# Normalised rows, conv rows and states of a hybrid decoder layer turned by DMA or kept feature-major, instead of by TensorE transposes

## The diff under test

- `turn`: the rows of a tile (bf16, up to 128 x 1024) go from `xb` to `xT` in one DMA transpose from SBUF to SBUF, issued by SyncE right after the rows are written, in place of eight TensorE transposes and a ScalarE copy out of PSUM.
- Conv norm: gain and shift are applied by VectorE on token rows (from a broadcast copy of the conv norm's parameters), ScalarE applies silu to the rows, and a DMA transpose writes `cat`. Before, ScalarE normalised the rows, TensorE turned them, and four ScalarE operations applied gain, shift and silu.
- States: `sca` and `scb` are loaded from feature-major copies that the host prepares. The last conv rows and the new sample rows are stored feature-major, and the host turns them.
- The last tile's second half is shifted without a wait for the store of the first half. PSUM banks of the output projection and of the conv, and the steps of the schedule, move accordingly.

```diff
-        def turn(c, bk):
+        def turn(c):
             b, tok0, n, x_ = c["b"], c["tok0"], c["n"], c["xb"]
-
-            def pe(e):
-                ins = None
-                for k in range(KC):
-                    ins = e.transpose(out=psb[:, bk * 1024 + k * n: bk * 1024 + (k + 1) * n],
-                                      in_=xb[:n, x_, k * 128:(k + 1) * 128], identity=ident_bf[:n, :n])
-                return ins
-            P.op("pe", pe, reads=[("xb", x_), "ident_bf"], writes=pst(bk))
-            P.op("act", lambda e: e.activation(out=xT[b][:, :, tok0:tok0 + n],
-                                               in_=psb[:, bk * 1024: bk * 1024 + KC * n].rearrange("p (k n) -> p k n", k=KC),
-                                               func=AF.Identity), reads=pst(bk), writes=[("xT", b, tok0)])
+            P.op("sp", lambda e: e.dma_start_transpose(out=xT[b][:, :, tok0:tok0 + n], in_=xb[:n, x_, :]),
+                 reads=[("xb", x_)], writes=[("xT", b, tok0)], dma="tr%d" % x_)
...
-                        ln_shift(c, 1, h, h + 1)
-                        store_rows(dst[:, h * 512:(h + 1) * 512], ("y", b, t, h), c["s"], n, slice(h * 512, h * 512 + 512), "e%d" % h)
+                        co = slice(h * 512, h * 512 + 512)
+                        P.op("dve", lambda e, co=co: e.scalar_tensor_tensor(
+                            out=xq[:n, c["s"], co], in0=xq[:n, c["s"], co], scalar=mv[:n, c["sl"], 2:3], in1=lnb[:n, 1, co],
+                            op0=ALU.mult, op1=ALU.add), reads=[("xq", c["s"]), ("mv2", c["sl"]), ("lnb", 1)], writes=[("xqh", h)])
+                        P.op("sp", lambda e, co=co: e.dma_start(out=dst[:, co], in_=xq[:n, c["s"], co]), reads=[("xqh", h)],
+                             writes=[("y", b, t, h)], dma="yend%d" % h)
...
-                for c_ in turns.pop(pos, []):
-                    turn(c_, 2 * ((state["up"] + 1) % 2) + nturn % 2)
-                    nturn += 1
...
                         shift_bf(c)
+                        turn(c)
...
-                    return [one, two, three] + ([] if last else [four, lambda: turn(c, 4)])
+                    return [one, two, three] + ([] if last else [four])
                 one()
                 two()
                 three()
                 four()
-                if not last:
...
-            def norm(i):
+            def gain(i):
                 (t, tok0, n) = tl[i]
                 pb, sl = 4 + i % 2, i % 2
-                rstd_b(n, sl, mvc, "c")
-                P.op("act", lambda e: e.activation(out=xnc[:n, sl, :], in_=ps[:n, bank(pb)], func=AF.Identity,
-                                                   scale=mvc[:n, sl, 2:3], bias=mvc[:n, sl, 3:4]),
-                     reads=list(pst(pb)) + [("mv2c", sl), ("mv3c", sl)], writes=[("xnc", sl)])
-
-            def s2(i):
+                P.op("dve", lambda e: e.scalar_tensor_tensor(out=xnc[:n, sl, :], in0=ps[:n, bank(pb)], scalar=mvc[:n, sl, 0:1],
+                                                             in1=lnb[:n, 2, 0:DA], op0=ALU.subtract, op1=ALU.mult),
+                     reads=list(pst(pb)) + [("mvc", sl), ("lnb", 2)], writes=[("xnc", sl)])
+
+            def shift(i):
                 (t, tok0, n) = tl[i]
-                sl, pb2 = i % 2, 6 + i % 2
-
-                def pe2(e):
-                    ins = None
-                    for ch in range(4):
-                        ins = e.transpose(out=ps[:, pb2 * 512 + ch * n: pb2 * 512 + (ch + 1) * n],
-                                          in_=xnc[:n, sl, ch * 128:(ch + 1) * 128], identity=ident[:n, :n])
-                    return ins
-                P.op("pe", pe2, reads=[("xnc", sl), "ident"], writes=pst(pb2))
+                sl = i % 2
+                P.op("dve", lambda e: e.scalar_tensor_tensor(out=xnc[:n, sl, :], in0=xnc[:n, sl, :], scalar=mvc[:n, sl, 2:3],
+                                                             in1=lnb[:n, 2, DA:2 * DA], op0=ALU.mult, op1=ALU.add),
+                     reads=[("xnc", sl), ("mv2c", sl), ("lnb", 2)], writes=[("xnc", sl)])
 
             def silu(i):
                 (t, tok0, n) = tl[i]
-                pb2 = 6 + i % 2
-                for ch in range(4):
-                    P.op("act", lambda e, ch=ch: e.activation(
-                        out=cat[b][:, ch, tok0:tok0 + n], in_=ps[:, pb2 * 512 + ch * n: pb2 * 512 + (ch + 1) * n],
-                        func=AF.Silu, scale=cc(C_LG + ch), bias=cc(C_LB + ch)),
-                        reads=list(pst(pb2)) + ["cst"], writes=[("cat%d" % b, ch, tok0)])
+                sl, q = i % 2, i % 3
+                P.op("act", lambda e: e.activation(out=cs[:n, q, :], in_=xnc[:n, sl, :], func=AF.Silu),
+                     reads=[("xnc", sl)], writes=[("cs", q)])
+                P.op("sp", lambda e: e.dma_start_transpose(out=cat[b][:, 0:4, tok0:tok0 + n], in_=cs[:n, q, :]),
+                     reads=[("cs", q)], writes=[("cat%d" % b, ch, tok0) for ch in range(4)], dma="tc%d" % q)
 
             def within(i, f):
                 if 0 <= i < nt:
@@ -924,15 +906,15 @@
 
             def mk(i):
                 def step():
-                    within(i - 1, norm)
-                    within(i - 3, silu)
+                    within(i - 1, shift)
+                    within(i - 1, silu)
                     within(i, s1)
-                    within(i - 2, s2)
                     within(i, stats)
+                    within(i, gain)
                 return step
-            return [mk(i) for i in range(nt + 3)]
-
-        def s3_steps(b):
+            return [mk(i) for i in range(nt + 1)]
+
+        def s3_steps(b, yb):
...
+            def cast(i):
+                cast_rows(ctx[i])
+                turn(ctx[i])
+
+            return (nt, get, s3, head, tail, cast)
...
         def state_load():
-            for r in range(4):
-                m = 128 if r < 3 else 96
-                P.op("sp", lambda e, r=r, m=m: e.dma_start(out=sast[:m, r, :], in_=sca[r * 128: r * 128 + m, :]),
-                     writes=[("sast", r)], dma="sa%d" % r)
-            P.op("sp", lambda e: e.dma_start(out=sbst, in_=scb), writes=[("sbst",)], dma="sbld")
-            P.op("sp", lambda e: e.dma_start(out=nas3[:, 0:29, :], in_=sca3[:, 1:30, :]), dma="st_nas0")
-            P.op("sp", lambda e: e.dma_start(out=nbs3[:, 0:1, :], in_=scb3[:, 1:2, :]), dma="st_nbs0")
+            P.op("sp", lambda e: e.dma_start(out=sast, in_=scaT), writes=[("sast", 0)], dma="sald")
+            P.op("sp", lambda e: e.dma_start(out=CB[:, :, :], in_=scbT), writes=[("CB", 0)], dma="sbld")
+            P.op("sp", lambda e: e.dma_start(out=nas3, in_=sca3[:, 1:30, :]), dma="st_nas0")
+            P.op("sp", lambda e: e.dma_start(out=nbs3, in_=scb3[:, 1:2, :]), dma="st_nbs0")
 
         def state_steps():
             def mk(ch):
                 def step():
-                    pb = 6 + ch % 2
-
-                    def pe(e):
-                        ins = None
-                        for r in range(4):
-                            m = 128 if r < 3 else 96
-                            ins = e.transpose(out=ps[:, pb * 512 + r * 128: pb * 512 + r * 128 + m],
-                                              in_=sast[:m, r, ch * 128:(ch + 1) * 128], identity=ident[:m, :m])
-                        return ins
-                    P.op("pe", pe, reads=[("sast", r) for r in range(4)] + ["ident"], writes=pst(pb))
                     w30 = cst[:, C_WA + ch * KA:C_WA + ch * KA + 30].unsqueeze(1).to_broadcast([128, NS, 30])
                     P.op("dve", lambda e: e.tensor_tensor(
                         out=prod.rearrange("p (s j) -> p s j", j=30),
-                        in0=ps[:, pb * 512: pb * 512 + 480].rearrange("p (s j) -> p s j", j=30), in1=w30, op=ALU.mult),
-                        reads=list(pst(pb)) + ["cst"], writes=[("prod", 0)])
+                        in0=sast[:, ch, :].rearrange("p (s j) -> p s j", j=30), in1=w30, op=ALU.mult),
+                        reads=[("sast", 0), "cst"], writes=[("prod", 0)])
                     P.op("dve", lambda e: e.tensor_reduce(out=redS[:, ch, :], in_=prod.rearrange("p (s j) -> p s j", j=30),
                                                           axis=AX.X, op=ALU.add), reads=[("prod", 0)], writes=[("redS", ch)])
                 return step
-
-            def last():
-                def pe(e):
-                    ins = None
-                    for ch in range(4):
-                        ins = e.transpose(out=ps[:, 6 * 512 + ch * 32: 6 * 512 + (ch + 1) * 32],
-                                          in_=sbst[:, ch * 128:(ch + 1) * 128], identity=ident[:32, :32])
-                    return ins
-                P.op("pe", pe, reads=[("sbst",), "ident"], writes=pst(6))
-                P.op("act", lambda e: e.activation(out=CB[:, :, :], in_=ps[:, 6 * 512: 6 * 512 + 128].rearrange("p (c t) -> p c t", c=4),
-                                                   func=AF.Identity), reads=pst(6), writes=[("CB", 0)])
```

(97 more changed lines are left out.)

8 lines of the change are left out of this document (removed).

## What the kernel has to compute

```python
def layer_norm(x, g, b):
    mu = mean(x, -1); var = mean((x - mu) ** 2, -1)
    return (x - mu) * rsqrt(var + 1e-5) * g + b

def swiglu(x, w_gate, w_up, w_down):
    return (silu(x @ w_gate) * (x @ w_up)) @ w_down

def token_mixers(h, ctx_a, ctx_b, ...):
    z = h @ w_in + b_in                                  # 1024 -> 2560
    a_val, a_gate, g_b, g_c, b_val = split(z, 5, -1)     # 512 columns each
    u = a_val * sigmoid(a_gate)
    ua, new_ctx_a = causal_depthwise(ctx_a, u, w_dw_a)   # 31 taps; new_ctx = last 30 rows
    ua = silu(layer_norm(ua + b_dw_a, ln_conv_g, ln_conv_b))
    v = g_c * b_val
    vb, new_ctx_b = causal_depthwise(ctx_b, v, w_dw_b)   # 3 taps; new_ctx = last 2 rows
    return concatenate([ua, g_b * vb], -1) @ w_o + b_o, new_ctx_a, new_ctx_b

# a = 2 ** 0.25
x = layer_norm(a * x + 0.5 * swiglu(x, f1_wg, f1_wu, f1_wd), ln_f1_g, ln_f1_b)
m, new_a, new_b = token_mixers(x, ...)
x = layer_norm(a * x + m, ln_mix_g, ln_mix_b)
x = layer_norm(a * x + 0.5 * swiglu(x, f2_wg, f2_wu, f2_wd), ln_f2_g, ln_f2_b)
# prompt: 8 sequences of 2048 tokens, contexts of zeros
# sample: 128 sequences of one token, contexts state_conv_a (30 rows) and state_conv_b (2 rows)
# all inputs and outputs float32; D_MODEL 1024, D_FF 2816, conv groups of 512 channels
```

## The kernel as it stood

| | before |
|---|---|
| time, median of 3 | 1251.27 us (1250.05 to 1251.96) |
| the profiled execution's own time | 1253.8 us |
| its span on the slowest core (core 5) | 1252.3 us |
| spans of the eight cores | 1241.4 to 1252.3 us |
| DMA traffic of the core | 143.34 MB, mean 114 GB/s |
| mean granted TensorE clock, core 5 | 0.991 |

### Profiler output for the unedited kernel

How to read it: one execution, slowest core, us unless ns; L and a number is a source line. 1 busy time by engine, 2 the same in 40 slices (tenths; PEclk the granted TensorE clock), 3 DMA queues, 4 the chain that set the end, 5 groups by cost and what they waited for, 6 DMA issues and landing times.

```text
span 1252.3 us, 19152 instructions; the slowest of 8 cores (1241.4 to 1252.3 us)
## 1 busy us (share of the span) xinstructions
PE 1200.6 (96%) x7044; PEld 635.6 (51%) x7044; DVE 545.4 (44%) x860; ACT 236.5 (19%) x419; POOL 149.6 (12%) x217
## 2 busy tenths in 40 slices
PE   4999999999999999999899899999989999999996
PEld 1444444466666444445554454444434466666442
DVE  0121226632222575566477843882215532222475
ACT  0111110022111011222622235242100011121000
POOL 1111121100000011101110111102201100000011
PEclk9999999999999999999999999999999999999998
DMA  9699993368445135884766544658973264542131
GB/s 134 104 143 173 172 126 102 96 132 133 81 69 84 53 102 132 183 159 76 142 149 161 130 91 68 166 139 146 189 126 101 85 137 69 84 68 35 52 121 67
DMA packets 50780, 143.34 MB, mean 114 GB/s; under 512 B 5953, under 2 KB 10433, under 8 KB 50673
## 3 DMA queue, kind: packets, MB, share of 16 engines
q0 software_dynamic: 28560, 74.49, 39.0%
q1 hardware_dynamic: 22129, 67.63, 17.8%
HBM read 188.93 MB, written 28.64 MB: 174 GB/s over the span
## 4 chain that ended last, share of the span: by engine, by line
PE 84%; DVE 6%; DMA 5%; issue 2%; ACT 2%; POOL 1%; SPq 0%; DVEq 0%; ACTq 0%; POOLq 0%
PE ps L535 54%; PE ps L522 26%; PE ps L759 2%; DMA sb_RW<-wd 2%; DMA sb_xT<-xpT 2%; DVE sb_stt L458 1%; DVE sb_xq L447 1%; PE ps L508 1%; DMA sb_xq<-xk 1%; ACT sb_RW L916 1%; DVE sb_xq L473 1%; DVE sb_xq L452 1%; ACT sb_RH L896 0%; PE ps L878 0%; PE ps L907 0%
## 5 line engine op out<-in xcount | busy, mean ns | idle before, releaser
L535 PE MATMUL ps<-sb_xT,sb_ring 128*128 128x512 bf16 (+2 forms) x4320 | 775.0, 340 | 19.4 <-DMA sb_xT<-xpT 15.8
L535 PEld LDWEIGHTS ps<-sb_xT,sb_ring 128*128 128x128 bf16 x4320 | 422.0, 98 | 355.9 <-issue 35.9
L554 DVE TENSOR_TENSOR sb_RH<-sb_sg,ps 128x512 bf16<-128x512 f32 (+2 forms) x220 | 128.8, 585 | 483.8 <-ACT sb_sg L552 464.6
L522 PE MATMUL ps<-sb_RW,sb_RH 128*128 128x512 bf16 x1408 | 309.7, 382 | 4.6 <-DMA sb_RW<-wd 4.6
L522 PEld LDWEIGHTS ps<-sb_RW,sb_RH 128*128 128x128 bf16 x1408 | 138.0, 98 | 170.7 <-issue 10.0
L552 ACT ACTIVATE sb_sg<-ps 128x512 f32<-128x512 f32 (+2 forms) x220 | 113.0, 514 | 578.5 <-PE ps L535 567.7
L432 POOL TENSOR_TENSOR sb_mv<-sb_mv,sb_neghalf 128x1 f32<-128x1 f32 (+1 forms) x51 | 54.8, 1074 | 504.1 <-DVE sb_mv L430 504.1
L447 DVE SCALAR_TENSOR_TENSOR sb_xq<-sb_xq,ps 128x1024 f32<-128x1024 f32 (+2 forms) x52 | 62.3, 1197 | 108.5 <-PE ps L522 104.2
L374 POOL DMA_DIRECT2D sb_ring<-wgu x87 | 47.5, 546 | 438.6 <-PE ps L535 414.2
L480 DVE SCALAR_TENSOR_TENSOR sb_xq<-sb_xq,sb_mv,sb_lnb 128x1024 f32<-128x1024 f32 (+2 forms) x52 | 65.7, 1263 | 14.7 <-POOL sb_mv L432 7.5
L458 DVE BATCH_NORM_STATS2 sb_stt<-sb_xq 128x6 f32<-128x512 f32 (+1 forms) x102 | 65.7, 685 | 5.7 <-DVE sb_xq L447 0.5
(11 more groups left out here) (70 smaller groups left out, 305.3 us busy)
## 6 DMA issues: line engine op xcount, KB each, us to landing
sb_ring<-wgu POOLq DMA_DIRECT2D x87, 512.0 KB, 5.5
xk<-sb_xq SPq DMA_DIRECT2D x32, 512.0 KB, 3.8
sb_xq<-xk SPq DMA_DIRECT2D x32, 512.0 KB, 5.3
sb_RW<-wd POOLq DMA_DIRECT2D x22, 512.0 KB, 14.1
sb_RH<-uscr SPq DMA_DIRECT2D x32, 263.0 KB, 7.1
sb_xq<-xp SPq DMA_DIRECT2D x16, 512.0 KB, 4.7
sb_ring<-win POOLq DMA_DIRECT2D x16, 512.0 KB, 5.6
yp<-sb_xq SPq DMA_DIRECT2D x15, 512.0 KB, 2.9
```

What stands on the lines that cost most here:

```text
L522: ins = e.matmul(ps[:n, bank(yb + h)], lhsT=lhs(f), rhs=rhs(f, h), start=(f == 0), stop=(f == nk - 1))
L535: ins = e.matmul(ps[:, bk * 512: bk * 512 + n], lhsT=ring[:, slot, cw:cw + 128], rhs=xT[b][:, k, tok0:tok0 + n], start=(k == 0), stop=(k = ...
L554: P.op("dve", lambda e: e.tensor_tensor(out=hT[:, f, tok0:tok0 + n], in0=sg[:, p_, :n], in1=ps[:, bu * 512: bu * 512 + n], op=ALU.mult), r ...
```

## Timing with the edit

Run time went down by 0.65%.

The changed kernel takes 1243.19 us (median of 5 runs, 1241.63 to 1246.71) where the kernel before takes 1251.84 us: a ratio of 0.9935, with a 95% interval of 0.9915 to 0.9955. That is faster by 8.6 us, where 44 us were forecast.

A forecast was written before the change was run, and what follows sets the result against it. The prediction took TensorE to bound every stage where the change acts. 36.6 us of work, 8.9 of waits and 2.05 at the end make 47.5; 1251.3 less 47.5 plus 3.5 of new waits gives 1207 us, range 1198 to 1236.

The forecast's parts named there:

- The transposes' work: On TensorE: row, second conv, state and state-output transposes leave its queue, with smaller forms 36.6 us of work.
- Ten microseconds for a turned tile should be hidden: SyncE's 51 transposes: blocks are needed a stage or at least four steps later, so even 10 us landing is hidden.
- The rival that the prediction priced at 1300 us: Each of 51 transposing DMAs holds queue or engines 15 us; row stages lose 100 us, about 1300 us; slower: 0.11.
- What leaves TensorE's queue leaves the time: Every stage where the change acts: TensorE bounds it, busy 1200.6 of 1252.3 us, so removed work and waits shorten the time.
- The waits for ScalarE and for turned rows: On TensorE: 3.9 us before turning normalised rows and 5.0 us for ScalarE at second conv transposes go, 8.9 us.
- 3.5 us of new waits: Mixing stages: two added VectorE passes per tile, some 24 us, make TensorE wait 3 to 4 us more.
- The end: Last row tile: its second half no longer waits for the store of its first, saving 2.05 us.

## Review

### Why the prediction was right and wrong

The direction was right, and for the reason given: TensorE bounds the kernel, and with its 56 transposes removed the down-projection of block 0 fell from 79.10 to 75.97 us. The forecast was 1207 us (1198 to 1236), the result 1243.19 us. Of the 44 us net that were to be gained, 8.6 came. Three steps failed, and a fourth was right in kind and too small.

1. **The transposes' work was read from the profile's busy time.** 36.6 us were put down for the transposes that leave TensorE. Busy time of a group of pipelined instructions counts the overlap with its neighbours. By the starts, eight bf16 transposes delay what follows by 0.45 us (busy: 0.61), four float32 ones by 0.43 us (busy: 0.60). That makes 26 us. With the row transposes of the kernel before issued twice, the down-projection of block 0 grew by 3.13 us for 56 of them, 0.056 us each. The term was too large by about 10.6 us. The Trainium skill, "TensorE: Matmul & The Clock Gate", section "Part 4: PE-mode transpose", gives about 275 ns for one of 128 x 128 bf16 in a kernel. The duration here was 219 ns in the median for bf16 (273 ns for float32), and the cost in the stream 56 ns (108 ns), and the measurement decides.

2. **Ten microseconds for a turned tile should be hidden, the prediction said, and so the DMA side was free.** It looked at who reads the turned tiles, not at what stands behind them in the same queue. This is the largest single loss that a run isolates. In the mixing of block 0 the conv matmuls waited 12.7 us on the slowest core, and 4.1 to 9.0 us on others, for scratch copies that stood in SyncE's queue behind a DMA transpose and three parameter loads; the kernel before, with two such loads and no transpose, waited 0. With the three loads behind the copies the kernel took 1234.82 us, 8.4 us less; with plain copies in place of the transposes it took 1235.49 us. Either is about enough, because what was used up was a slack of 2.2 to 5.7 us. With only the new one of the three loads moved it took 1243.11 us, as if nothing had been done. The rival that the prediction priced at 1300 us, a transpose that holds its queue far longer than a copy, was thus the right mechanism: 7.7 us against 4.7 us on core 5 for the tile in question (medians of six cores 7.2 and 4.5 us). Its size was off: not 15 us each, and it hurt once and not 51 times.

3. **What leaves TensorE's queue leaves the time, the prediction said of every stage.** In the mixing of block 1 and the second up-projection of block 0 it did not. The transposes removed there weigh about 16.6 us by their pitch (the distance between starts), and the stages' medians fell by 7.5 us. The counter-test agrees: with each row transpose of the kernel before issued twice, these stages grew by 1.6 us where the pitch says 7.6. TensorE has waits on VectorE in these stages that a transpose in front merely fills. The waits for ScalarE and for turned rows that went, about 6.9 us there, came back as longer waits on VectorE: for conv weights from 5.8 to 8.4 us, for the up-projection's buffers from 2.8 to 6.4 us, for conv inputs from 0 to 4.5 us (core 5).

4. **3.5 us of new waits were allowed for because VectorE gets more work.** These waits are there, and one part is shown: with one of the two added passes left out, the new waits for conv inputs fell from 4.5 to 1.3 us on every core, though the kernel's ratio moved only from 0.9935 to 0.9923, within its interval. So the allowance had its mechanism right. What it left out are the waits for conv weights and for the up-projection's buffers, 6.2 us more than before, which stayed with that pass left out. With 21.8 us of other VectorE work left out and the parameter loads late, the kernel took 1236.02 us, where it had taken 1234.82, but the median core took 1223.3 us, where it had taken 1227.2. So the amount of VectorE work is a part of these waits, at about a fifth of its size. The order in which VectorE does it is the likeliest reason for the rest, from the timelines alone; that cause stays open.

The end was a smaller miss. The second half of the last tile no longer waits 2.05 us for the first half's store, and its store lands 2.3 us sooner after TensorE's last matmul (7.5 us against 9.8). But the last stage became only 0.5 us shorter: between that landing and the last instruction 3.8 us pass now, and 2.0 before. Of the 1.8 us more on core 5, 1.4 pass between SyncE's last own instruction and GpSimd's answer to it, where 0.03 us passed before, and the rest in SyncE's final list of waits, one for each DMA semaphore, of which 44 were still to be taken at the landing and 34 before. Why GpSimd's answer comes later was not tried.

The main cause of the outcome, stated once: TensorE got rid of about 26 us of transposes, which makes the kernel faster; 8.4 us of that were lost to one wait for the conv's scratch copies behind the queue's new transposes and the parameter loads, as the kernel with these loads moved shows (1234.82 us against 1243.19), and about 9 us were swallowed in two stages where TensorE waits on VectorE. Against the forecast of 44 us the gap adds up roughly, though medians and the slowest core are mixed in it: 10.6 us of work that was never there, 8.4 us for the copies, 16 us in these two stages (16.6 of transposes and 6.9 of waits were to go, 7.5 went), 1.6 us at the end, less the 3.5 that were allowed, make 33 of 35 us.

### What to carry to other kernels

Cost a short instruction on a pipelined engine by the distance between starts around it, with and without it, and ask in each stage whether the engine already waits for something behind it; there the instruction is filler and its removal pays little. When work moves to a DMA queue, list what is issued behind it and how much slack that has, since a slack of a few microseconds is soon used up by what goes ahead; loads that are needed late belong behind those needed soon. An in-order engine passes on waits: look first at what another engine waits for when it stands behind passes that must themselves wait (here read from timelines, not tried). When the metric is the slowest of several cores, read the median core too: a variant that took 21.8 us of work away looked useless by the slowest and gave the median core 4 us.

### What the runs showed of the hardware

A DMA transpose from SBUF to SBUF of 128 x 1024 bf16 landed 3.6 us after its issue in the median, a plain copy of the same bytes in 256-byte pieces 3.5 us. Beside weight loads the transpose held its queue for 4.8 to 10.9 us and the copy for 4.3 to 4.9 us on six cores, and the weight load issued beside it landed after 11.4 to 17.0 us against 7.4 to 8.8 us. Over the kernel queue q1 took 25.1% of the 16 engines' time with transposes and 21.4% with copies of as many bytes (78.73 MB), each on its slowest core.

A wait costs more than its length. During the 12.7 us wait the granted clock fell to its lower level (1.2 GHz) and stood there for 10.2 us, from 531.2 to 541.4 us, the last 2.5 of them after the matmuls had started again. In the mean from 484 to 583 us it was 0.95, where it was 1.00 in the kernel before. The timeline of TensorE, changed kernel, then the kernel with the three loads late:

```profile
538.87 4.87 PE L748 MATMUL ps<-sb_RH,sb_dgb 128*32 128x512 bf16 x64 [12.68 <-DMA sb_RH<-uscr]
...
545.51 3.64 PE L748 MATMUL ps<-sb_RH,sb_dgb 128*32 128x512 bf16 x64
```

```profile
525.67 3.64 PE L748 MATMUL ps<-sb_RH,sb_dgb 128*32 128x512 bf16 x64 [0.70 <-DMA sb_RH<-uscr]
```

The same 64 matmuls take 4.87 us after the long wait and 3.64 us after the short one.
